# V rows of the expert layer as one stream across the tiles, 96 of them moved from the first two tiles to the last three

### What does this kernel compute?

```python
def decoder_layer(x, ...):
    mix, ... = token_mixer(x, ...)
    x1 = layer_norm(ALPHA * x + mix, ln1_g, ln1_b)
    return layer_norm(ALPHA * x1 + peer(x1, p), ln2_g, ln2_b)

def peer(x, p):
    q = (xf @ p['peer_wq']).reshape(n, PEER_HEADS, 2, PEER_HALF)
    s1 = jnp.einsum('nhd,hkd->nhk', q[:, :, 0], p['peer_k1'])
    s2 = jnp.einsum('nhd,hkd->nhk', q[:, :, 1], p['peer_k2'])
    ...                                   # top 16 of the sums: idx, gate = softmax
    h = jnp.einsum('nhkd,nd->nhk', peer_u[idx], x)
    a = gelu(h) * gate
    return jnp.einsum('nhk,nhkd->nd', a, peer_v[idx])
```

### What was edited?

The V rows become a stream of their own. A function at build time deals all 576 V rows, in the order of the slots, to the half steps of U rows: the first two tiles' 96 half steps get 96 V rows, in all one each, and the other 96 of these tiles are dealt, with the last three tiles' own, over the last 192 half steps, at most to 8 rows behind the U rows; the 8 that are left come at the end. A tile's final normalization follows where its last V row has gone by. The V rows of tile 1 no longer end before tile 0 begins. Weights of V rows, gates and indices are kept for three tiles and not for two, with the dot, its gelu and the product in one buffer; two buffers move from the V ring to the U ring (in the first 72 slots, the rest of the mixed stage and the last three tiles U has 10, 8 and 12 places instead of 7, 6 and 10, and V 6, 4 and 17 instead of 9, 6 and 19). The gates follow the dots by two groups of four slots in every tile. The plan of the V rows that VectorE adds is made anew, with the half step's rows as its measure of when they come.

```diff
-U_PLACES = ([0, 1, 2, 3, 4, 5, 10], [0, 1, 2, 3, 10, 11], [0, 1, 2, 3] + list(range(6, 12)))
-V_PLACES = ([0, 1, 2, 3, 4, 5, 6, 7, 8], [0, 1, 2, 3, 4, 5], [0, 1, 2, 3, 4, 5] + list(range(9, 22)))
-
-V_LAG = {1: 4, 0: 4, 2: 8, 3: 8, 4: 8}
-GATE_LAG = 4
+U_PLACES = (list(range(10)), list(range(6)) + [9, 10], list(range(6)) + list(range(9, 15)))
+V_PLACES = (list(range(6)), list(range(4)), list(range(4)) + list(range(6, 19)))
+
+BEHIND, V_IN_MIXED = 8, 96
+GATE_GROUPS = 2
 
 LAST_BY_VECTOR = 8
 
...
-SLOT, LANDING, IN_FLIGHT = 2.6, 4.0, 4
+ROW, LANDING, IN_FLIGHT = 1.3, 4.0, 4
...
-AHEAD_PLACES = 7
+AHEAD_PLACES = 4
...
+def v_rows():
+
+    order = [(t, k) for t in ORDER for k in range(n_slots(t))]
+    steps = [(t, c) for t in ORDER for c in range(n_slots(t) // HALF_STEP)]
+    mixed = sum(n_slots(t) for t in ORDER[:2]) // HALF_STEP
+    rows, ends, done = {}, {}, 0
+    for s, step in enumerate(steps):
+        if s < mixed:
+            upto = V_IN_MIXED * (s + 1) // mixed
+        else:
+            upto = V_IN_MIXED + (len(order) - BEHIND - V_IN_MIXED) * (s + 1 - mixed) // (len(steps) - mixed)
+        upto = max(done, min(upto, HALF_STEP * (s + 1) - BEHIND))
+        rows[step] = order[done:upto]
+        for t, k in rows[step]:
+            if k + 1 == n_slots(t):
+                ends[steps[s + 2]] = t
+        done = upto
+    return rows, order[done:], ends
+
+
+ROWS, TAIL, ENDS = v_rows()
 
 
 def part_of(t, h):
...
-            if c == 1 and t != ORDER[0]:
-                s.append(("final", ORDER[0]))
+            if (t, c) in ENDS:
+                s.append(("final", ENDS[t, c]))
...
-    s.append(("final", ORDER[-1]))
+    s += [("tail",), ("final", ORDER[-1])]
...
-    for n, (t, c) in enumerate(steps):
-        came = max(came + HALF_STEP * SLOT, done[n - IN_FLIGHT] + LANDING if n >= IN_FLIGHT else 0.0)
+    for n, step in enumerate(steps):
+        came = max(came + (HALF_STEP + len(ROWS[step])) * ROW, done[n - IN_FLIGHT] + LANDING if n >= IN_FLIGHT else 0.0)
         vector = max(vector, came) + HALF_STEP * DOT
         tensor = max(tensor + load[1][n], came)
-        ready = c * HALF_STEP - STEP_SLOTS
-        last = c + 1 == n_slots(t) // HALF_STEP
-        for k in range(max(0, ready), ready + HALF_STEP + (STEP_SLOTS if last else 0)):
+        for t, k in ROWS[step]:
             if k and vector + V_BY_VECTOR < tensor + V_BY_TENSOR:
...
-        ring_u = [view(5888 + 1024 * i, DM) for i in range(4)] + early_rows[0:2] + [wring[:, i, :] for i in (0, 1, 2, 3, 6, 7)]
-        ring_v = [view(a, DM) for a in (9984, 20224, 21248, 22272)] + [disc[:, 0:DM], small[:, SM["h0"][0]:SM["h0"][0] + DM]] + \
-                 early_rows[2:5] + [wring[:, 4 + i, :] for i in range(2)] + [view(27008 + 1024 * i, DM) for i in range(4)] + \
+        ring_u = [view(a, DM) for a in (5888, 6912, 7936, 8960, 21248, 22272)] + early_rows[0:3] + [wring[:, i, :] for i in (6, 7, 0, 1, 2, 3)]
+        ring_v = [view(a, DM) for a in (9984, 20224)] + [disc[:, 0:DM], small[:, SM["h0"][0]:SM["h0"][0] + DM]] + \
+                 early_rows[3:5] + [wring[:, 4 + i, :] for i in range(2)] + [view(27008 + 1024 * i, DM) for i in range(4)] + \
                  [xT[:, :, :].rearrange("p a b -> p (a b)")[:, DM * i:DM * i + DM] for i in range(4)] + \
                  [hgT[:, :, :].rearrange("p a b -> p (a b)")[:, DM * i:DM * i + DM] for i in range(2)] + [view(11008, DM)]
 
...
-            for t in ORDER:
-                first, end = slot_base[t], slot_base[t] + n_slots(t)
-                for q in range(first, end):
-                    u_row(q)
-                    if q - V_LAG[t] >= first:
-                        v_row(q - V_LAG[t])
-                for q in range(end - V_LAG[t], end):
-                    v_row(q)
+            for t, c in ROWS:
+                rows = [slot_base[o] + k for o, k in ROWS[t, c]]
+                for i in range(HALF_STEP):
+                    u_row(slot_base[t] + HALF_STEP * c + i)
+                    for q in rows[1:] if i else rows[0:1]:
+                        v_row(q)
+            for o, k in TAIL:
+                v_row(slot_base[o] + k)
 
 
         @block.tensor
...
-            def weigh(t, slots):
-
-                tn, ns, base = TILES[t][1], n_slots(t), slot_base[t]
-                for k in slots:
+            def weigh(rows):
+
+                for t, k in rows:
+                    tn, ns, base = TILES[t][1], n_slots(t), slot_base[t]
                     q = base + k
                     if k == 0:
                         enter(("po", t, 0)), enter(("po", t, 1))
-                    if on_dve[q]:
-                        continue
-                    d = q - by_dve[q]
-                    pe.wait_ge(diag_s, d + 1)
-                    pe.wait_ge(g_v[v_at.place[q]], 16 * v_at.nth[q])
-                    for hf in range(2):
-                        last = mm(bank[6 + hf][0:tn, :], diagonal[diag_at[d]][:, 0:tn], ring_v[v_at.place[q]][:, 512 * hf:512 * hf + 512],
-                                  start=k == 0, stop=t > 1 and all(on_dve[q + 1:base + ns]))
-                    last.then_inc(v_used, 1)
+                    if not on_dve[q]:
+                        d = q - by_dve[q]
+                        pe.wait_ge(diag_s, d + 1)
+                        pe.wait_ge(g_v[v_at.place[q]], 16 * v_at.nth[q])
+                        for hf in range(2):
+                            last = mm(bank[6 + hf][0:tn, :], diagonal[diag_at[d]][:, 0:tn], ring_v[v_at.place[q]][:, 512 * hf:512 * hf + 512],
+                                      start=k == 0, stop=not folded[t] and all(on_dve[q + 1:base + ns]))
+                        last.then_inc(v_used, 1)
+                    if k + 1 == ns and folded[t]:
+
+                        pe.wait_ge(v_used_d, by_dve[q])
+                        for hf in range(2):
+                            last = mm(bank[6 + hf][0:tn, :], s("fold") if t == 0 else ident, acc[:, 512 * hf:512 * hf + 512],
+                                      start=False, stop=True)
+                        last.then_inc(v_used, 1)
 
             def do_peer(t, c):
-                behind = STEP_SLOTS + (t in (2, 3)) * GATE_LAG
-                weigh(t, range(max(0, HALF_STEP * c - behind), max(0, HALF_STEP * c - behind + HALF_STEP)))
-
-            def do_last(t):
-                weigh(t, range(n_slots(t) - STEP_SLOTS - (t in (2, 3)) * GATE_LAG, n_slots(t)))
-                if t < 2:
-
-                    pe.wait_ge(v_used_d, by_dve[slot_base[t] + n_slots(t) - 1])
-                    for hf in range(2):
-                        last = mm(bank[6 + hf][0:TILES[t][1], :], s("fold") if t == 0 else ident, acc[:, 512 * hf:512 * hf + 512],
-                                  start=False, stop=True)
-                    last.then_inc(v_used, 1)
+                weigh(ROWS[t, c])
+
+            def do_tail():
+                weigh(TAIL)
...
-                    if k >= STEP_SLOTS:
-                        behind = 1 + (t in (2, 3)) * GATE_LAG // STEP_SLOTS
-                        if k % STEP_SLOTS == 0 and k // STEP_SLOTS >= behind:
-                            gated(t, k // STEP_SLOTS - behind)
-                        if t != ORDER[-1]:
-                            add_row(t, k - STEP_SLOTS)
+                                           op0=ALU.mult, op1=ALU.add, accum_out=act_of[:, n % 3, k:k + 1]).then_inc(dots, 1)
+                    if k % STEP_SLOTS == 0 and k // STEP_SLOTS >= GATE_GROUPS:
+                        gated(t, k // STEP_SLOTS - GATE_GROUPS)
+                for row in ROWS[t, c]:
+                    add_row(*row)
 
             def do_last(t):
-                for c in range(n_slots(t) // STEP_SLOTS - 1 - (t in (2, 3)) * GATE_LAG // STEP_SLOTS, n_slots(t) // STEP_SLOTS):
+                for c in range(n_slots(t) // STEP_SLOTS - GATE_GROUPS, n_slots(t) // STEP_SLOTS):
                     gated(t, c)
-                for k in range(n_slots(t) - (LAST_BY_VECTOR if t == ORDER[-1] else STEP_SLOTS), n_slots(t)):
-                    add_row(t, k)
+
+            def do_tail():
+                for row in TAIL:
+                    add_row(*row)
 
...
-            def diagonals(t, slots):
-                n, tn, base = ORDER.index(t), TILES[t][1], slot_base[t]
-                eye = s("fold") if t == 0 else ident
-                act.wait_ge(a_s, groups_to(t, slots[0] // STEP_SLOTS))
-                for k in slots:
-                    q = base + k
+            def diagonals(rows):
+                for t, k in rows:
+                    n, tn, q = ORDER.index(t), TILES[t][1], slot_base[t] + k
                     if on_dve[q]:
                         continue
+                    act.wait_ge(a_s, groups_to(t, k // STEP_SLOTS))
                     d = q - by_dve[q]
                     if diag_before[d] is not None:
                         act.wait_ge(v_used, by_pe[diag_before[d]])
```

(14 more changed lines are left out.)

### Where does the old version spend its time?

The page is one execution under the profiler, slowest core; times in us unless marked ns, Lnnn a source line. Parts: engine busy times, 40 slices in busy tenths (PEclk is TensorE's granted clock), DMA queues, the critical chain, the costliest instruction groups (busy, mean ns, idle before and its releaser), DMA issues.

```text
span 1933.4 us, 16786 instructions
## 1 busy us (share of the span) xinstructions
PE 1545.5 (80%) x4829; PEld 763.0 (39%) x4829; DVE 1308.0 (68%) x3093; ACT 436.5 (23%) x1034; POOL 1231.3 (64%) x1370
## 2 busy tenths in 40 slices
PE   7998969878998887896489687877778786777776
PEld 5787645445554443352133232322333232222222
DVE  6841358898887977767898777566777536444445
ACT  2343112254433220301121111111212112111111
POOL 0073026776677565667777777777777767777772
PEclk9998979999999898898799999989989998999999
DMA  6363458998999998989999999999999999999996
GB/s 228 114 164 96 131 204 320 400 330 333 349 379 397 364 367 325 383 310 344 403 409 408 409 409 409 409 410 409 409 409 410 409 409 404 409 409 409 409 409 256
DMA packets 186699, 675.08 MB, mean 349 GB/s; under 512 B 20976, under 2 KB 23456, under 8 KB 186192
## 3 DMA queue, kind: packets, MB, share of 16 engines
q0 software_dynamic: 167056, 609.25, 81.5%
q1 hardware_dynamic: 17632, 59.51, 8.7%
q10 hardware_dynamic: 1920, 5.24, 0.7%
HBM read 669.71 MB, written 3.69 MB: 348 GB/s over the span
## 4 chain that ended last, share of the span: by engine, by line
PE 25%; DMA 25%; POOL 21%; DVE 18%; issue 9%; ACT 3%; ACTq 0%; POOLq 0%; DVEq 0%; SPq 0%
DMA region<-in_pu,region 12%; PE bank L1022 8%; DMA wring<-in_pu,region 5%; POOL region L690 5%; POOL region L677 5%; POOL wring L677 5%; DMA region<-in_pv,region 5%; DVE region L1484 3%; PE bank L917 3%; DVE wring L1484 2%; POOL xT L690 2%; PE bank L825 1%; PE first_banks L917 1%; PE bank L731 1%; PE first_banks L825 1%
## 5 line engine op out<-in xcount | busy, mean ns | idle before, releaser
L1022 PE MATMUL bank<-region,small 128*128 128x512 f32 (+1 forms) x724 | 361.4, 641 | 108.7 <-ACT small L1775 67.0
L690 POOL DMA_INDIRECT region<-in_pv,region x320 | 326.9, 1022 | 156.9 <-issue 80.5
L1484 DVE CUSTOM_DVE_ANT_0 wring<-wring,first_banks 128x1024 f32<-128x1024 f32 x228 | 275.6, 1219 | 204.6 <-DMA wring<-in_pu,region 203.6
L677 POOL DMA_INDIRECT region<-in_pu,region x298 | 312.9, 1050 | 158.7 <-issue 80.1
L677 POOL DMA_INDIRECT wring<-in_pu,region x278 | 274.4, 987 | 110.4 <-issue 68.6
L1484 DVE CUSTOM_DVE_ANT_0 region<-region,first_banks 128x1024 f32<-128x1024 f32 x156 | 189.1, 1219 | 128.8 <-DMA region<-in_pu,region 128.1
L1022 PEld LDWEIGHTS bank<-region,small 128*128 128x128 f32 (+1 forms) x724 | 135.5, 197 | 317.2 <-issue 222.1
L1022 PE MATMUL bank<-region 128*128 128x512 f32 x364 | 173.6, 611 | 40.7 <-DMA region<-in_pv,region 25.1
L1484 DVE CUSTOM_DVE_ANT_0 region<-region 128x1024 f32<-128x1024 f32 x142 | 171.5, 1225 | 35.3 <-DMA region<-in_pu,region 33.6
L1783 ACT ACTIVATE region<-region 128x4 f32<-128x4 f32 x144 | 29.6, 205 | 721.5 <-DVE region L1484 721.3
L1775 ACT ACTIVATE small<-small,region 128x128 f32<-128x128 f32 (+1 forms) x315 | 101.9, 385 | 238.6 <-DVE region L1453 211.4
(11 more groups left out here) (362 smaller groups left out, 2404.6 us busy)
## 6 DMA issues: line engine op xcount, KB each, us to landing
wring<-in_w SPq DMA_DIRECT2D x100, 512.0 KB, 6.9
region<-in_pv,region POOLq DMA_INDIRECT x320, 11.5
region<-in_pu,region POOLq DMA_INDIRECT x298, 10.5
wring<-in_pu,region POOLq DMA_INDIRECT x278, 14.9
region<-in_w SPq DMA_DIRECT2D x4, 512.0 KB, 6.3
small<-in_small ACTq DMA_DIRECT2D x1, 1669.0 KB, 9.0
xT<-in_xT SPq DMA_DIRECT2D x1, 1536.0 KB, 12.7
region<-in_x SPq DMA_DIRECT2D x3, 512.0 KB, 14.8
```

The source lines that it names most:

```text
L677: pool.indirect_dma_start(ring_u[u_at.place[q]], None, io["pu"], bass.IndirectOffsetOnAxis(ind[:, k:k + 1], 0)).then_inc(g_u[u_at.place[q] ...
L690: pool.indirect_dma_start(ring_v[v_at.place[q]], None, io["pv"], bass.IndirectOffsetOnAxis(ind[:, k:k + 1], 0)).then_inc(g_v[v_at.place[q] ...
L1022: last = mm(bank[6 + hf][0:tn, :], diagonal[diag_at[d]][:, 0:tn], ring_v[v_at.place[q]][:, 512 * hf:512 * hf + 512], start=k == 0, stop=t ...
L1484: V.tensor_tensor_reduce(out=ring_u[u_at.place[q]], in0=ring_u[u_at.place[q]], in1=first_banks[:, :] if t > 1 else x1[t], scale=1.0, scala ...
```

### What were the times without the change?

| | |
|---|---|
| time, median of 3 runs | 1939.38 us (1937.05 to 1941.57) |
| profiled execution, its own time | 1935.17 us |
| its span | 1933.4 us |
| TensorE busy | 1545.5 us, 80% |
| VectorE busy | 1308.0 us, 68% |
| ScalarE busy | 436.5 us, 23% |
| GpSimd busy | 1231.3 us, 64% |
| bytes moved by DMA | 675.08 MB, of which the gathers 609.25 MB |
| mean DMA rate | 349 GB/s |

### What was expected?

The prediction took DMA to bound the last three tiles and the engines' pace to decide the mixed stage: 135 us gained there, 123 paid, 12 us faster, about 1927; undisturbed tile borders made it 1924 us, range 1888 to 1960.

### What happened to the run time?

Change in run time: +1.4%.

The kernel became slower: 1966.47 us (median of 6 runs, 1965.05 to 1967.97) against 1940.38 us, a ratio of 1.0138 (95% interval 1.0125 to 1.0151). That is 26 us more, where 15 us less was forecast.

What follows compares the result with a forecast made beforehand.

Steps and rivals of the forecast that it cites:

- The price in the last three tiles: Last three tiles, DMA-bound: 96 V rows moved in at 1.28 us each add 123 us, hidden by nothing.
- The gain in the mixed stage: First two tiles' slots beside the mixer: the stage falls from 675 to 540 us, 135 us gained.
- the 90%: Mixed stage: TensorE and VectorE, before 85% and 80% busy, reach 90% with the DMA relieved and a longer early U ring.
- 486 us: Mixed stage: work that TensorE and VectorE each need with 96 V rows, split evenly, some 20 on VectorE.
- Two figures on the way to the 486 us: Mixed stage: TensorE busy about 570 us when scaled to 675 us, and about 340 us left without V rows.
- slack of one stage: Mixed stage's DMA: 328, 371 and 342 GB/s against 409, about 80 us of unmoved bytes.
- The rival that the forecast named: Mixed stage held by chains between engines, not DMA: both 82 to 85% busy, 580 us, time 1967 us; slower given 0.33.
- The cost of TensorE's V rows: Mixed stage: each V row takes TensorE four products of about 0.49 us, 1.9 us.
- The rest of the change: Beyond the moved rows, only undisturbed tile borders were counted: they may add a little, about 1927 to 1924 us.

### Why was the prediction wrong?

The main cause: a V row that moves costs 1.295 us in the last three tiles and gives back 1.0 us in the mixed stage, the first two tiles' 192 slots beside the mixer (for all 96 rows 124.3 us against 96.1), because the first 70 of these slots were held by VectorE's work and its waits for TensorE, and not by the rows. The rows taken out of those slots bought nothing. Two kernels that differ only in the number of moved rows, and in the plan that follows from it, show it (the buffers of before in both): with 88 rows more moved the last three tiles grew by 114.7 us (1015.6 to 1130.3), the mixed stage shrank by 99.7 us (936.4 to 836.7), and at 500 us both had done 70 dots. From 300 to 500 us VectorE was busy 171 and 174 us in these two, waited 25 and 24 us for TensorE, and never for a gather.

**The price in the last three tiles** was right. The forecast was 96 x 1.28 = 123 us, not hidden by anything; measured from the first dot of these tiles to the end of the span it is 124.3 us. In all eight kernels of the experiments this stage is 1006.4 us plus about 1.29 us for each row moved into it (8, 69 or 96), within 4 us.

**The gain in the mixed stage** was the term that was mis-sized. The step that failed is the 90%: the forecast gave both engines 486 us of work in the stage, let them run 90% busy, and so shortened it by 135 us, from 675 to 540. It became 96 us shorter. The work was about right: from 250 us to the stage's end at 831 TensorE is busy 480 us and VectorE 475. But they needed 581 us for it, 83% and 82%, as in the kernel before, 84% and 79%. In the first part it was not the DMA that held the share down. There VectorE does the mixer's scores, softmax and top-16 between the dots (from 300 to 500 us the dots are 73 of its 171 busy us) and waits for TensorE, 20 us in these 200, and 5 us for gathers (all in the kernel after). In the kernel after, shortening the first 70 dots by 0.54 us each took 15.1 us off the stage; halving TensorE's products for the V rows there took 1.1 us; taking all 35 V rows out of these slots put the dots ahead by 3.5 slots only, with the DMA at half its rate and VectorE busy 44 to 49 of 50 us between 350 and 450 us. Which engine held these slots in the kernel before was not tried; the chain of work that ended last ran through TensorE's V rows for 25% of 285 to 500 us there, and for 10% in the kernel after, so there TensorE may have been as near to holding them.

Two figures on the way to the 486 us do not come out of the forecast's own rows: scaled to 675 us TensorE is busy 580 us and not 570, and 570 less 132 rows of 1.9 us is 319 and not 340. Put right, they would have made the forecast gain a little larger, so they are not why it missed.

**The average over the stage** hid this. The forecast read 328, 371 and 342 GB/s as slack of one stage (about 80 us of unmoved bytes; by these rates it is 92). Behind slot 70 the rows did hold the pace, and there the trade was good: in the two kernels named above 61 rows fewer brought 99.7 us, 1.63 us each. About half of this is less waiting of VectorE for U rows (90.4 us to 38.7), the other half V rows that VectorE no longer adds itself (79.7 us to 36.1). From the kernel before to the one after the busy shares moved in opposite ways, too: from 285 to 500 us TensorE's fell from 88% to 78% and VectorE's from 87% to 85%, behind it they rose from 85% to 89% and from 76% to 82%. With 27 more rows taken out of the second part, 34 being left, a slot still took 2.66 us after 2.71, as VectorE then waited 32 us for TensorE where it had waited 6.

**The rival that the forecast named** came nearest: chains between the engines hold the stage, both stay at 82 to 85%, it needs 580 us, the time is 1967 us. Measured are 82% and 83%, 581 us and 1966.47 us. The cause that it names is shown for the first 70 slots alone; behind them the rows mattered. That the time agrees within 1 us is in part luck, for the rival left out the rest of the change, which cost and gave back some us of its own (below).

**The cost of TensorE's V rows** was not saved in full either. From 285 to 500 us the profile has 94 records (products) fewer for V rows, which at the 460 ns of before would be 43 us, but TensorE's busy time for them fell by 32 us, 102.1 to 70.4; the granted clock fell from 0.95 to 0.85 beside it. This cost little: in the two kernels that differ in 88 moved rows VectorE waited for TensorE 25 and 24 us from 300 to 500 us, at a clock of 0.81 and 0.92.

**The rest of the change** the forecast left out but for a small gain. It is worth little here, but not nothing. With 8 rows moved and the old buffers, the one stream and the later gates gave 1955.15 us against 1934.84 (ratio 1.0112, interval 1.0092 to 1.0133): 18.6 us more span, of which 9.2 lie in the last three tiles (8 rows) and 9.4 in the mixed stage. Which part of the change costs these 9.4 us was not tried. The two rings' new sizes cost 43 us where 184 rows stay, as V gathers then wait for places (157 us against 91 with the old sizes) and the U gathers stand behind them in one queue, and made no loss with 96 rows (1968.98 us with the old sizes, 1966.47 with the new). So in spans: 18.6 us, then 15.0 for moving 88 rows, less 5.4 for the rings, is the 28.2 us lost. Each of these is a difference of two single executions, and those of one kernel lie up to 12 us apart, so the 5.4 and the 9.4 are near the noise. Seen from the change's own rings the move even pays: with nearly all rows put back and all else kept the kernel took 1998.38 us. The move repairs a loss that the smaller V rings would have brought, and against the kernel before it is a loss.

### What carries over to other kernels?

Before work is moved from a stage with slack into a saturated one, cut the first stage where its mix of work changes, and ask in each part who holds the pace: if a unit's pace stays the same at 250 and at 348 GB/s, taking transfers away there buys nothing. An engine that is 80% busy with a chain of small waits is not 20% free: reckon with the busy share that it has now in each part until an experiment shows more. When a change bundles a move with new buffer sizes, run the four combinations: here the move gained 32 us in the new buffers and lost 14 in the old ones.

### What did the runs show of the hardware that was not expected?

The granted clock of TensorE fell as its work grew thinner, and a part of its saved busy time was lost. V rows on TensorE, 285 to 500 us (busy us, records, granted clock, DMA share, GB/s), before and then after:

```profile
285.00:500.00 215.00, 102.12 (x222) 0.95 0.93 342
```

```profile
285.00:500.00 215.00, 70.38 (x128) 0.85 0.76 269
```

A record took 460 ns of busy time before and 550 ns after. With the V rows dealt so that none lay in that part, TensorE was busy 18 of 50 us from 350 to 400 us, idle up to 18.0 us at a stretch, and the clock stood at 0.54 of 2.4 GHz, that is, mostly at its lower level of 1.2 GHz. The Trainium skill, "TensorE: Matmul & The Clock Gate", section "What's actually happening", states that the array falls to 1.2 GHz when it has been idle; this trace agrees, with its 0.54.

The gathers, 512 KB each, held 409 GB/s over hundreds of microseconds in each of these kernels (from 1200 to 1900 us in all ten). The Trainium skill, "DMA: Bandwidth & Descriptors", section "Where 436 GB/s comes from", gives 435 GB/s as the ceiling of the fabric and about 358 GB/s as a core's half of its memory stack's rate. Here the kernel ran on one core and passed the second figure for as long as it had rows to fetch; for such gathers the measured 409 decides.
